# Layer-output products moved into the block inversion of a delta-rule mixer on one Trainium2 core

## What was changed

Unit 1 is multiplied first. Unit 0 is cut into eight parts of three matmuls (`kept_rows`): three parts ahead of the key transposes, one behind them, one ahead of the levels, and one in each of the levels 1 to 3. The accumulator keeps banks 4 to 7 through the levels, whose two halves now share a bank of 512 columns, so that they stay in banks 0 to 3. The key transposes and ScalarE's copy of them come ahead of the matrices, in two halves. The key factors `pr_kd` are made by ScalarE, not VectorE, and VectorE makes `rw_B` and `rw_K` first. `dve_add` is replaced by `add_row` in the levels 2 and 4. The ring slot of unit 0 is given back in level 4.

```diff
         pr_lw, pr_a = carve(B0, 4, SEQ), carve(B0 + 1024, 4, SEQ)
         pr_L, pr_E1 = carve(B0 + 2048, 4, SEQ), carve(B0 + 3072, 4, SEQ)
         pr_E2, pr_E3 = carve(B0 + 4096, 4, SEQ), carve(B0 + 5120, 4, SEQ)
-        pr_kd = carve(B0 + 6144, 4, SEQ)
+        pr_kd = carve(4 * SEQ, 4, SEQ)
 
         kk_sq = xT[:, 4:6, :]
 
...
             pe.wait_ge(ml_done, l + 1)
 
             pe.wait_ge(acc_used, 2 * pe_u.acc)
-            pe_mix_unit(pe_ring, 0, first=True, final=False)
-            pe.wait_ge(rw_sig, 8 * (l + 1))
+            pe_mix_unit(pe_ring, 1, first=True, final=False)
+            pe.wait_ge(rw_sig, 12 * l + 8)
             for c in range(2):
                 last = pe.matmul(psum[:, 0, c * SEQ:(c + 1) * SEQ], small[:, W_G2 + c * P:W_G2 + (c + 1) * P],
                                  uT[:, U_GD, :], start=True, stop=True)
...
                     last = pe.transpose(psum[:, 2, t * SEQ + c * P:t * SEQ + (c + 1) * P],
                                         uT[:, U_V + c, t * P:(t + 1) * P], T["ident"])
             last.then_inc(rw_gv, 1)
-            pe_mix_unit(pe_ring, 1, first=False, final=True)
-            end_project(3)
-
-            pe.wait_ge(rw_built, 3 * l + 1)
+            def kept_rows(part):
+                t, c, n = part // 4, part // 2 % 2, part % 2
+                last = pe_mix_part(pe_ring, 0, c, t, n, start=False, stop=(c == 1))
+                if part % 4 == 3:
+                    last.then_inc(acc_ready, 1)
+
+            for part in range(3):
+                kept_rows(part)
             pe.wait_ge(rw_made, MADE * (l + 1))
+            pe.wait_ge(rw_built, 4 * l + 1)
+            for dp in range(4):
+                for t in range(TILES):
+                    for w, src in enumerate((rw_B, rw_K)):
+                        n = 2 * t + w
+                        last = pe.transpose(psum[:, dp, n * P:(n + 1) * P], src[:, dp, t * P:(t + 1) * P], T["ident"])
+                if dp % 2:
+                    last.then_inc(rw_BKr, 1)
+            kept_rows(3)
+
+            pe.wait_ge(rw_built, 4 * l + 2)
             for dd in range(2):
+                pe.wait_ge(rw_BKc, 2 * l + dd + 1)
                 for j in range(4):
                     dp, t = 2 * dd + j // 2, j % 2
                     for a, o in CORNERS:
...
                 last.then_inc(rw_mats, 1)
 
             for dp in range(2):
-                pe.wait_ge(rw_built, 3 * l + 2 + dp)
+                pe.wait_ge(rw_built, 4 * l + 3 + dp)
                 mats(dp)
-            pe.wait_ge(acc_used, 2 * pe_u.acc)
-            for dp in range(4):
-                for t in range(TILES):
-                    for w, src in enumerate((rw_B, rw_K)):
-                        n = 4 * dp + 2 * t + w
-                        last = pe.transpose(psum[:, 4 + n // 4, n % 4 * P:(n % 4 + 1) * P],
-                                            src[:, dp, t * P:(t + 1) * P], T["ident"])
-            last.then_inc(rw_BKr, 1)
             for dp in range(2, 4):
                 pe.wait_ge(rw_masked, 8 * l + 2 * (dp - 1))
                 mats(dp)
-            pe.wait_ge(rw_BKc, l + 1)
+            kept_rows(4)
 
             def level(lv):
                 first, final = lv == 1, lv == 5
 
                 def one(at, dst_bank, left, right, held, dd, a, j):
                     i = 8 * dd + 4 * a + j
-                    return pe.matmul(psum[at, dst_bank, j * HD:(j + 1) * HD], left[held, i, 0:HD], right[held, i, 0:HD],
-                                     start=True, stop=True)
+                    return pe.matmul(psum[at, dst_bank, a * SEQ + j * HD:a * SEQ + (j + 1) * HD], left[held, i, 0:HD],
+                                     right[held, i, 0:HD], start=True, stop=True)
 
                 for dd in range(2):
                     if first:
-                        pe.wait_ge(rw_masked, 8 * l + 4 * (dd + 1))
+                        pe.wait_ge(rw_masked, 8 * l + 2 * dd + 6)
                     else:
                         pe.wait_ge(rw_Tn, 18 * l + 4 * (lv - 2) + 2 * dd + 1)
                     for order in (((0, 0), (1, 1)), ((0, 1), (1, 0))):
                         for j in range(4):
                             for a, o in order:
-                                last = one(half(1 - o), (4 if first else 0) + 2 * dd + a, rw_mb, rw_T, half(o), dd, a, j)
+                                last = one(half(1 - o), 2 * dd, rw_mb, rw_T, half(o), dd, a, j)
                     last.then_inc(rw_Yr, 1)
+                if lv < 4:
+                    kept_rows(4 + lv)
                 for dd in range(2):
                     pe.wait_ge(rw_Yc, 10 * l + 2 * (lv - 1) + dd + 1)
                     if not first:
...
                         for j in range(4):
                             if not final:
                                 for a, o in order:
-                                    one(half(o), 2 * dd + a, rw_TT, rw_Y, half(1 - o), dd, a, j)
+                                    done = one(half(o), 2 * dd, rw_TT, rw_Y, half(1 - o), dd, a, j)
+                                    if lv == 4 and dd == 0 and j == 0 and order[0] == (0, 0) and a == 0:
+                                        done.then_inc(ring_free[pe_ring.next], 1)
                             for a, o in order:
-                                last = one(half(1 - o), 4 + 2 * dd + a, rw_Y, rw_TT, half(1 - o), dd, a, j)
+                                last = one(half(1 - o), 2 * dd + 1, rw_Y, rw_TT, half(1 - o), dd, a, j)
                     last.then_inc(rw_ZT, 1)
 
             for lv in range(1, 6):
                 level(lv)
+            pe_u.acc += 1
+            pe.wait_ge(acc_used, 2 * pe_u.acc)
             pe.wait_ge(rw_Tn, 18 * (l + 1))
             pe.wait_ge(rw_pool, 2 * l + 2)
 
...
             pe.wait_ge(rw_y_taken, 4 * (l + 1))
             pe.matmul(psum[:, 0, :], T["ones_head"], rw_y.rearrange("p c n -> p (c n)"), start=True, stop=True)\
               .then_inc(rw_css, 1)
-            pe.wait_ge(acc_used, 2 * pe_u.acc)
             pe.wait_ge(low_ready, pe_ring.units + 3)
             pe.wait_ge(o_low, pe_u.o + 3)
 
...
                 for dp in range(4):
                     act.activation(dst[:, dp, :], psum[:, bank + dp // 2, dp % 2 * SEQ:(dp % 2 + 1) * SEQ],
                                    ACT.Sigmoid, bias=col(l, bias + dp)).then_inc(rw_sig, 1)
+            act.drain()
+            for dp in range(4):
+                act.activation(pr_kd[:, dp, :], pr_a[:, dp, :], ACT.Identity, bias=rw_om[:, dp % 2:dp % 2 + 1],
+                               scale=col(l, V_KA + dp % 2)).then_inc(rw_sig, 1)
             act.preload_act_table(ACT.Exp)
             act.wait_ge(rw_L, 2 * l + 1)
+            act.activation(pr_E2, pr_L, ACT.Exp, scale=HALF).then_inc(rw_made, 1)
             act.activation(pr_E1, pr_L, ACT.Exp, scale=-HALF).then_inc(rw_made, 1)
-            act.activation(pr_E2, pr_L, ACT.Exp, scale=HALF).then_inc(rw_made, 1)
             act.wait_ge(rw_L, 2 * l + 2)
             act.activation(pr_E3, pr_lw, ACT.Exp, scale=-HALF).then_inc(rw_made, 1)
             act.wait_ge(rw_gv, 2 * l + 1)
             act.copy(rw_g.rearrange("p c n -> p (c n)"), psum[:, 0, :])
             act.wait_ge(rw_gv, 2 * l + 2)
             act.copy(rw_v.rearrange("p t n -> p (t n)"), psum[:, 2, :]).then_inc(rw_made, 1)
+            for dd in range(2):
+                act.wait_ge(rw_BKr, 2 * l + dd + 1)
+                act.copy(rw_BK[:, 2 * dd:2 * dd + 2].rearrange("p d t w n -> p (d t w n)"),
+                         psum[:, 2 * dd:2 * dd + 2, :].rearrange("p b n -> p (b n)")).then_inc(rw_BKc, 1)
             act.wait_ge(ml_done, l + 1)
             act_mix_o(2)
-            act.wait_ge(rw_BKr, l + 1)
-            act.copy(rw_BK.rearrange("p d t w n -> p (d t w n)"), psum[:, 4:8, :].rearrange("p b n -> p (b n)"))\
-               .then_inc(rw_BKc, 1)
             for lv in range(1, 6):
                 for dd in range(2):
                     act.wait_ge(rw_Yr, 10 * l + 2 * (lv - 1) + dd + 1)
                     if lv > 1:
                         act.wait_ge(rw_ZT, 10 * l + 2 * (lv - 2) + dd + 1)
-                    bank = (4 if lv == 1 else 0) + 2 * dd
                     dst = rw_Y[:, tiles_of(dd), :].rearrange("p (b i) n -> p b (i n)", b=2)
-                    src = psum[:, bank:bank + 2, 0:SEQ]
+                    src = psum[:, 2 * dd, :].rearrange("p (b n) -> p b n", b=2)
                     if lv > 1:
                         dst, src = blocks(dst, lv, dd == 0), blocks(src, lv, dd == 0)
                     act.copy(dst, src).then_inc(rw_Yc, 1)
...
             v = nc.vector
 
             for dp in range(4):
-                v.wait_ge(rw_sig, 8 * l + dp + 1)
+                v.wait_ge(rw_sig, 12 * l + dp + 1)
                 if dp < 2:
                     last = v.tensor_tensor_scan(pr_L[:, dp, :], T["keep"][:, 0:SEQ], pr_lw[:, dp, :], 0.0,
                                                 ALU.mult, ALU.add)
...
```

(37 more changed lines are left out.)

## What the kernel has to compute

```python
def rwkv7_scan(r, k, v, kk, a, decay, reverse):
    ...
    def step(S, inp):
        r_t, k_t, v_t, kk_t, a_t, w_t = inp
        sa = jnp.einsum('bhvk,bhk->bhv', S, -kk_t)
        S = (S * w_t[:, :, None, :] + sa[..., None] * (kk_t * a_t)[:, :, None, :]
             + v_t[..., None] * k_t[:, :, None, :])
        return S, jnp.einsum('bhvk,bhk->bhv', S, r_t)
    ...
def second_block(...):
    for l in range(DEPTH):
        x = x + 0.5 * swiglu(...)
        ...
        x = x + jnp.concatenate([y_conv, y_rwkv, y_ret, y_mla], axis=-1) @ w_out[l]
        x = x + 0.5 * swiglu(...)
    return rmsnorm(x, final_norm)
```

## Baseline

| | |
|---|---|
| time, median of 3 (range) | 2004.7 us (2002.12 to 2004.8) |
| profiled execution: time, span | 2003.11 us, 2001.5 us |
| PE busy | 1949.2 us, 97% of the span |
| VectorE (DVE) busy | 1414.9 us, 71% |
| ScalarE (ACT) busy | 1014.6 us, 51% |
| granted TensorE clock | 0.999 |
| chain that ended last | PE 82%, DVE 8%, ACT 6% |

### Profiler output for the unedited kernel

The page is one execution under the profiler, slowest core; times in us unless marked ns, Lnnn a source line. Parts: engine busy times, 40 slices in busy tenths (PEclk is TensorE's granted clock), DMA queues, the critical chain, the costliest instruction groups (busy, mean ns, idle before and its releaser), DMA issues.

```text
span 2001.5 us, 35061 instructions
## 1 busy us (share of the span) xinstructions
PE 1949.2 (97%) x14534; PEld 1677.1 (84%) x14534; DVE 1414.9 (71%) x2010; ACT 1014.6 (51%) x1177; POOL 36.9 (2%) x58
## 2 busy tenths in 40 slices
PE   9999999999999999999999989999999999989998
PEld 7999987777896777788889878888888899778887
DVE  5555556787887678877874876777777756857776
ACT  4444446566675767644452625444544443535443
POOL 1000000000000000000000000000000000100000
PEclk9999999999999999999999999999999999999999
DMA  8445524788333679645554113555455554105552
GB/s 285 168 156 176 195 88 183 258 315 341 122 106 105 261 274 362 257 161 188 188 191 176 64 66 120 185 186 185 173 189 189 189 190 148 65 4 177 186 187 111
DMA packets 42076, 358.80 MB, mean 179 GB/s; under 512 B 4832, under 2 KB 4976, under 8 KB 8161
## 3 DMA queue, kind: packets, MB, share of 16 engines
q1 hardware_dynamic: 38720, 341.83, 46.2%
q0 software_dynamic: 3232, 15.19, 2.4%
HBM read 355.88 MB, written 1.12 MB: 178 GB/s over the span
## 4 chain that ended last, share of the span: by engine, by line
PE 82%; DVE 8%; ACT 6%; DMA 1%; issue 1%; DVEq 1%; ACTq 0%; SPq 0%
PE psum L482 16%; PE psum L483 15%; PE psum L484 15%; PE psum L943 14%; PE psum L945 7%; DVE ring_lo L496 2%; PE psum L2992 2%; ACT ring_hi L490 1%; PE psum L770 1%; PE psum L1772 1%; DVE ring_lo L1177 1%; PE psum L1785 1%; ACT ring_hi L1172 1%; PE psum L1800 1%; PE psum L1415 1%
## 5 line engine op out<-in xcount | busy, mean ns | idle before, releaser
L943 PE MATMUL psum<-xT_both,ring_hi 128*128 128x512 f32 x1344 | 475.2, 395 | 1.6 <-DVE xT_both L553 1.6
L496 DVE TENSOR_TENSOR ring_lo<-ring,ring_hi 128x3072 fp32r<-128x3072 f32 (+1 forms) x118 | 391.8, 3320 | 77.8 <-ACT ring_hi L490 77.2
L945 PE MATMUL psum<-xT_both,ring_lo 128*128 128x256 f32 x1344 | 377.6, 281 | 0.0
L490 ACT CAST ring_hi<-ring 128x3072 fp32r<-128x3072 f32 (+1 forms) x118 | 321.0, 2722 | 75.5 <-DMA ring<-mix_w 73.4
L943 PEld LDWEIGHTS psum<-xT_both,ring_hi 128*128 128x128 f32 x1344 | 252.4, 188 | 60.2 <-issue 2.5
L484 PE MATMUL psum<-xT_both,ring_lo 128*128 128x256 f32 x960 | 269.7, 281 | 0.0
L945 PEld LDWEIGHTS psum<-xT_both,ring_lo 128*128 128x128 f32 x1344 | 254.5, 189 | 3.1
L1177 DVE TENSOR_TENSOR ring_lo<-ring,ring_hi 128x2048 fp32r<-128x2048 f32 x86 | 195.7, 2288 | 46.4 <-ACT ring_hi L1172 46.4
L995 ACT COPY scratch<-psum 128x512 f32<-128x512 f32 x84 | 49.3, 587 | 275.2 <-PE psum L945 275.0
L484 PEld LDWEIGHTS psum<-xT_both,ring_lo 128*128 128x128 f32 x960 | 180.3, 188 | 0.0
L1172 ACT CAST ring_hi<-ring 128x2048 fp32r<-128x2048 f32 x86 | 162.5, 1905 | 14.4 <-DMA ring<-moe_w 14.4
(11 more groups left out here) (499 smaller groups left out, 3759.8 us busy)
## 6 DMA issues: line engine op xcount, KB each, us to landing
ring<-ff_w SPq DMA_DIRECT2D x88, 1536.0 KB, 6.5
ring<-moe_w SPq DMA_DIRECT2D x94, 1024.0 KB, 6.7
ring<-mix_w SPq DMA_DIRECT2D x20, 1536.0 KB, 6.6
ring<-dil_qk SPq DMA_DIRECT2D x23, 1024.0 KB, 4.8
ring<-proj_w SPq DMA_DIRECT2D x16, 1024.0 KB, 4.8
ring<-dil_v SPq DMA_DIRECT2D x8, 1536.0 KB, 6.5
ring<-sb_w SPq DMA_DIRECT2D x8, 1536.0 KB, 7.6
scratch<-rel_dram POOLq DMA_DIRECT2D x16, 384.0 KB, 4.3
```

The costliest lines, as they stand in the source:

```text
L490: nc.scalar.copy(ring_hi[:, s, 0:floats], ring[:, s, 0:floats]).then_inc(high_ready, 1)
L496: nc.vector.tensor_tensor(ring_lo[:, s, 0:floats], ring[:, s, 0:floats], ring_hi[:, s, 0:floats].bitcast(F32), ALU.subtract).then_inc(low_ ...
L943: nc.tensor.matmul(psum[:, bank, :].rearrange("p (w n) -> p w n", w=2), ring_hi[:, s, cols], xT_both[:, :, k, :], start=(k == 0), stop=False)
L945: last = nc.tensor.matmul(psum[:, bank, 0:SEQ], ring_lo[:, s, cols], xT_hi[:, k, :], start=False, stop=(k == KC - 1))
```

## Forecast, written ahead of the run

VectorE was taken to set the pace ahead of the inversion, with no engine full inside it. Levels starting 3.7 us earlier, less 1.1 us lost inside, net 2.6 us per layer, 5.2 for two: 1999.5 us, range 1995.5 to 2003.8.

## Measured

About level: a run takes 0.37% more time than it did.

The kernel became slower: 2012.93 us (median of 18 runs, 2007.21 to 2018.48) against 2005.56 us (18 runs, 2002.12 to 2011.19). The ratio is 1.0037, 95% interval 1.003 to 1.0044. The forecast was 1999.5 us, 1995.5 to 2003.8.

A forecast was written before the change was run, and what follows sets the result against it.

The forecast's parts named there:

- the price of the later weight transfers: Last levels of the inversion: the later slot release moves weight transfers there, DMA at 4 GB/s; they should land in time.
- The case that the prediction called the strongest against it: Levels: parts hide nowhere, additions delay copies, weight transfers lengthen PE's issue gaps; 5 us per layer back against 3.7, 2007.3 us.
- The chance of 0.06: Whole kernel: the forecast chance that the change makes it slower by over 0.2%.
- two pieces of work taken from VectorE: Ahead of the levels: key factors, 1.38 us, and the addition to x, 2.37 us, leave VectorE; 3.75 us per layer.
- the factors of the keys: Ahead of the levels: 1.38 us leaves VectorE; ScalarE pays about half of eight sigmoids' 3.03 us, and VectorE waits little.
- the 2.1 us of products put into the levels: Levels: three parts of PE work between first and second products; about half vanishes in existing waits, about 1.1 us lost.
- the forecast net of 2.6 us per layer: Whole layer: levels beginning about 3.7 us earlier, less about 1.1 us lost inside them; 5.2 us for two layers.

## Afterwards

### Why the prediction was wrong

It forecast 5.2 us faster, and the kernel became 7.4 us slower. The main cause is one line of the change: the ring slot of the first quarter is given back in level 4 of the inversion, not ahead of it, so that two 1.5 MB weight loads run through the last levels. With that late release alone, and nothing else changed, the old kernel took 2016.37 us against 2005.34. With the loads moved behind the scan, the split of those weights moved with them and all else of the change kept, it took 2004.86 us; the two stages were 7.8 us shorter than in the changed kernel.

- The step that failed is the price of the later weight transfers. They were put at no cost, because they should still land in time. They did (no engine waits for them behind the scan), but the step looked at the consumer of the weights and not at what else the DMA carries. Between 1774.2 and 1780.1 us the DMA engines moved 2.15 MB of weights, and no instruction packet started; in the old levels one of 16 KB started every 3.8 us. PE then stood 2.12 us in the middle of a run of matmuls without a wait. The Trainium skill ("Runtime: NRT & Kernel Launch", Instruction fetch mechanics) says that instructions come in 16 KiB blocks over a DMA queue and that crossing a block is mostly hidden. The trace agrees with the block, and here the crossing was not hidden.
- That the late packet, and not the traffic in some other way, stops PE is read from the order of the rows; no run moved the packets alone. The order is regular: with and without loads PE goes on 1.2 to 1.7 us after a packet's end, while the packet itself starts 1.1 to 1.8 us after PE last went on, and 3.6 to 4.3 us after beside the loads, in both layers of the changed kernel and of the one with the late release alone. PE's matmuls went no slower beside the loads: 125 took 3.79 us, and in the last run of the old kernel's levels 128 took 3.82 us:

```profile
1770.20 3.82 PE psum L2992 x128
```

- The clock was in no term. Behind the gaps the scan ran at a mean granted clock of 0.90 and 0.82, and took 1.0 and 2.2 us longer for the same matmuls. In the old kernel the clock stayed at 1.00 through gaps of up to 1.8 us; the longer ones at the end of the levels were followed by 1.2 GHz. The Trainium skill ("TensorE: Matmul & The Clock Gate", What's actually happening) says that activity releases a throttle that is the default. The trace agrees, with the fall behind the gaps of the last level. No run parted the fall from the gap.
- The case that the prediction called the strongest against it named three losses and gave 2007.3 us. One of them, that the weight transfers lengthen PE's issue gaps, was the right mechanism; the others, products that hide nowhere and additions that delay copies, were not the cause. The chance of 0.06 was much too low, and the clock was missing from the price.
- The levels were to begin 3.7 us earlier, by two pieces of work taken from VectorE; they began 1.3 to 1.4 us earlier. Both pieces did leave VectorE, but one of them, the factors of the keys, took ScalarE 2.08 us, not the 1.5 that were forecast, and it stands in ScalarE's chain ahead of the exponentials. These began 5.6 us after the stage's start in the old kernel and 7.8 us after it in the new one, and VectorE waited 0.96 us for the factors. The first row is from the timeline before, the others from the timeline after:

```profile
1729.00 1.06 ACT L3159 ACTIVATE scratch<-scratch 128x1024 f32<-128x1024 f32 x1
...
1735.28 2.08 ACT L3172 ACTIVATE scratch<-scratch,rw_om,vec 128x256 f32<-128x256 f32 x4
...
1737.39 1.29 DVE L3265 TENSOR_TENSOR scratch<-scratch 128x512 f32<-128x512 f32 x2 [0.96 <-ACT scratch L3172]
...
1738.67 1.06 ACT L3176 ACTIVATE scratch<-scratch 128x1024 f32<-128x1024 f32 x1
```

- Of the 2.1 us of products put into the levels about half was to vanish in waits, and that was about right. Without the loads in them the levels took 27.7 and 27.1 us against 26.1 and 26.6, 0.4 to 1.6 us more per layer; doing the products twice cost 1.55 us in two layers for 4.1 us of work. In the kernel without the loads in its levels these began 1.7 and 1.4 us earlier than in the old one, so its stages were only 0.2 and 1.1 us shorter: the forecast net of 2.6 us per layer was not there, loads or no loads.

3.3 us of the 9.9 us between the two profiled spans are a fall of the clock at 1118 us, in unchanged code, where the rows show PE busy throughout, just ahead of it with matmuls of one and two columns. The old kernel runs the same matmuls there without a fall. The profile of the kernel with the doubled products has falls of the same kind some 30 us ahead of both stages; that of the old kernel, that of the late release alone and that of the one with the loads behind the scan have none there. So it comes and goes, and its share of the 7.4 us is not known.

### What to carry to other kernels

When a change moves the release of a buffer, ask what its load will meet, not only whether it lands in time: a stretch of many small matmuls takes 16 KB of instructions by DMA too, here every 3.8 us. A stretch in which DMA is idle and PE shows "issue" gaps inside runs without waits is such a place. Price a gap of PE with the clock behind it, and move work from one engine to another only after looking where it stands in the other's chain.

### What the runs showed of the hardware

Beside weight loads at 364 GB/s no instruction packet started for 5.9 us, and for 6.9 us with the late release alone (360 GB/s), where in the levels of the old kernel one starts every 3.8 us. In 64x64 matmuls PE stood up to 1.8 us at the end of a packet's worth of instructions even with DMA at 4 GB/s, and went on 1.2 to 1.7 us after the next packet's end. Gaps of PE of 2.12 and 2.78 us behind the loads were followed by scans at mean clocks of 0.90 and 0.76; the gaps of up to 1.8 us in the levels of the old kernel were followed by no fall of the clock. A ScalarE activation of 128x256 with a scale and a bias per partition, SBUF to SBUF, took 0.52 us (four in 2.08), where the sigmoids of the same size took 0.38 from PSUM (eight in 3.03).
